# Five stack buffers and six weight slots in a decoder layer on eight cores

**Trace summary.** The page is one execution under the profiler, slowest core; times in us unless marked ns, Lnnn a source line. Parts: engine busy times, 40 slices in busy tenths (PEclk is TensorE's granted clock), DMA queues, the critical chain, the costliest instruction groups (busy, mean ns, idle before and its releaser), DMA issues.

```text
span 3467.5 us, 52143 instructions; the slowest of 8 cores (3451.3 to 3467.5 us)
## 1 busy us (share of the span) xinstructions
PE 3295.9 (95%) x18132; PEld 1561.3 (45%) x18459; DVE 1356.9 (39%) x2127; ACT 1237.6 (36%) x2014; POOL 486.9 (14%) x494
## 2 busy tenths in 40 slices
PE   4899799879999999999999999999999999999997
PEld 3444345334544454444544445444544445444453
DVE  3221454235431644234442444325443354424443
ACT  2111444234422553225522455215432255223541
POOL 0000000000000311014110131003110041101400
PEclk8999999989999999999999999999999999999999
DMA  9977999987764643555444653446435564446432
GB/s 204 215 170 137 198 231 198 212 231 223 192 200 176 210 166 123 188 180 200 156 150 154 215 190 135 163 169 217 158 132 191 165 220 148 146 161 214 164 139 75
DMA packets 103836, 617.10 MB, mean 178 GB/s; under 512 B 14240, under 2 KB 22688, under 8 KB 48544
## 3 DMA queue, kind: packets, MB, share of 16 engines
q1 hardware_dynamic: 82128, 522.24, 43.3%
q0 software_dynamic: 12240, 82.58, 15.6%
q10 hardware_dynamic: 9216, 8.92, 0.8%
HBM read 608.70 MB, written 87.56 MB: 201 GB/s over the span
## 4 chain that ended last, share of the span: by engine, by line
PE 81%; DMA 7%; ACT 4%; DVE 4%; issue 3%; POOL 0%; SPq 0%; DVEq 0%; another core or an unknown queue 0%; ACTq 0%; POOLq 0%
PE ps L690 52%; PE ps L769 14%; PE ps L801 3%; PE ps L832 3%; DMA sb_hid<-ascratch 3%; PE ps L928 2%; DMA sb_wslots<-wscratch 2%; DMA sb_wslots<-w_kv 1%; PE ps L735 1%; PE ps L745 1%; PE ps L703 1%; PE ps L706 1%; ACT sb_gv L1204 1%; ACT sb_sq L1052 1%; DMA wscratch<-sb_xg 1%
## 5 line engine op out<-in xcount | busy, mean ns | idle before, releaser
L690 PE MATMUL ps<-sb_xg,sb_wslots 128*128 128x512 bf16 x3510 | 776.3, 379 | 6.1 <-DVE sb_hid L1349 2.2
L690 PEld LDWEIGHTS ps<-sb_xg,sb_wslots 128*128 128x128 bf16 x3584 | 350.0, 98 | 425.0 <-issue 5.0
L769 PE MATMUL ps<-sb_hid,sb_wslots 128*128 128x512 bf16 x2415 | 533.3, 379 | 2.5
L690 PE MATMUL ps<-sb_gv,sb_wslots 128*128 128x512 bf16 x2302 | 509.5, 380 | 11.9 <-DVE sb_hid L1366 9.2
L690 PE MATMUL ps<-sb_xn,sb_wslots 128*128 128x512 bf16 (+1 forms) x1954 | 452.8, 377 | 30.9 <-DMA sb_wslots<-w_kv 16.7
L1349 DVE TENSOR_TENSOR sb_hid<-ps,sb_tmpf 128x512 bf16<-128x512 f32 x330 | 228.2, 692 | 581.4 <-PE ps L690 468.9
L769 PEld LDWEIGHTS ps<-sb_hid,sb_wslots 128*128 128x128 bf16 x2464 | 241.2, 98 | 290.6
L690 PEld LDWEIGHTS ps<-sb_gv,sb_wslots 128*128 128x128 bf16 x2352 | 230.3, 98 | 287.3 <-issue 11.8
L690 PEld LDWEIGHTS ps<-sb_xn,sb_wslots 128*128 128x128 bf16 x2016 | 191.2, 99 | 253.6 <-issue 59.2
L1052 ACT ACTIVATE sb_sq<-sb_hr 128x512 bf16<-128x512 f32 x320 | 196.0, 616 | 281.9 <-DVE sb_hr L1546 271.0
L690 PE MATMUL ps<-sb_hid,sb_wslots 128*128 128x512 bf16 x1251 | 291.2, 379 | 1.7
(11 more groups left out here) (164 smaller groups left out, 3211.2 us busy)
## 6 DMA issues: line engine op xcount, KB each, us to landing
sb_wslots<-wscratch SPq DMA_DIRECT2D x300, 1024.0 KB, 5.8
sb_wslots<-wscratch SPq DMA_DIRECT2D x100, 704.0 KB, 4.1
wscratch<-sb_wslots SPq DMA_DIRECT2D x42, 1024.0 KB, 19.1
sb_hid<-ascratch SPq DMA_DIRECT2D x256, 135.8 KB, 4.6
sb_wslots<-ffn_w_gu POOLq DMA_DIRECT2D x27, 1024.0 KB, 22.3
sb_wslots<-w_in POOLq DMA_DIRECT2D x18, 1024.0 KB, 12.9
sb_hr<-x SPq DMA_DIRECT2D x8, 2048.0 KB, 10.9
y<-sb_hr SPq DMA_DIRECT2D x8, 2048.0 KB, 8.9
```

The costliest lines, as they stand in the source:

```text
L690: ins = e.matmul(po[:, 0:n], wv[:, c, cc * P:(cc + 1) * P], src[:, c, 0:n], start=c == 0, stop=c == DC - 1)
L769: ins = e.matmul(po[:, :], wv[:, j, :], hid[:, j, :], start=j == 0, stop=j == FC - 1)
```

**Old kernel.**

- median of 3 executions: 3460.51 us (lowest 3459.6)
- profiled execution: 3469.07 us, span 3467.5 us
- span of the eight cores: 3451.3 to 3467.5 us
- TensorE busy: 3295.9 us, 95% of the span
- VectorE, ScalarE, GpSimd busy: 39%, 36%, 14%
- chain that ended last: PE 81%, DMA 7%, ACT 4%, DVE 4%, issue 3%
- `sb_wslots<-wscratch`, 1024 KB: 300 loads, 5.8 us to landing
- `sb_wslots<-ffn_w_gu`, 1024 KB: 27 casts, 22.3 us to landing
- `wscratch<-sb_wslots`, 1024 KB: 42 stores, 19.1 us to landing
- `sb_hid<-ascratch`, 135.8 KB: 256 stack transfers, 4.6 us to landing

**Task.**

```
h = x + 1/2 * SwiGLU_1(RMSNorm(x))
n = RMSNorm(h);  P = n @ W_in + b_in    # [A_value | A_gate | B_u | B_v | gate_A | gate_B]
  A: GLU -> causal depthwise conv (width 31) -> LayerNorm -> swish -> w_a_out
  B: GELU -> u, v -> LayerNorm(v) -> chunked (128) causal spatial gating -> w_b_out
  merged = (sigmoid(gate_A) * y_A + sigmoid(gate_B) * y_B) @ W_out
h = h + merged
h = h + CrossAttn(RMSNorm(h), RMSNorm(mem))   # 4 heads over 256 memory tokens
h = h + 1/2 * SwiGLU_2(RMSNorm(h))
y = RMSNorm(h)
```

**Change tried.**

`NST`, the number of stack buffers, goes from 3 to 5, and `NSLOT`, the number of weight slots, from 7 to 6. Three stack buffers stay in the rows of `hid` that are idle during the convolution; the other two get memory of their own. SyncE's program lists five stacks where it listed three, ahead of the next weights, and three behind them where it listed five. The weight positions in that program that are written with `NSLOT` move with it.

```diff
-NSLOT = 7
+NSLOT = 6
-NST = 3
+NST = 5
-    stack = hid[:, 8:24, :].rearrange("p a b -> p (a b)")[:, 0:NST * 4 * STW].rearrange(
-        "p (s g m) -> p s g m", s=NST, g=4)
+    stack3 = hid[:, 8:24, :].rearrange("p a b -> p (a b)")[:, 0:3 * 4 * STW].rearrange("p (s g m) -> p s g m", s=3, g=4)
+    stack2 = sb("stacks", [P, 2, 4, STW], BF16)
+
+    def stack(s):
+        return stack3[:, s, :, :] if s < 3 else stack2[:, s - 3, :, :]
...
-                    e.dma_start(out=stack[32 * j:32 * j + 32, s, :, :].rearrange("p g m -> p (g m)")[:, 0:4 * STW - 4],
+                    e.dma_start(out=stack(s)[32 * j:32 * j + 32, :, :].rearrange("p g m -> p (g m)")[:, 0:4 * STW - 4],
...
-        stacks(0, 0, 3)
+        stacks(0, 0, 5)
         weights(m0 + 7)
-        stacks(0, 3, 8)
+        stacks(0, 5, 8)
...
             weights(a0 + 2)
-            stacks(it, 0, 3)
+            stacks(it, 0, 5)
...
             weights(a0 + 6)
-            stacks(it, 3, 8)
+            stacks(it, 5, 8)
...
-                    ins = e.matmul(pc[32 * g:32 * g + 32, :], wc[:, g, s, :], stack[:, n % NST, g, 4 * s:4 * s + TT],
+                    ins = e.matmul(pc[32 * g:32 * g + 32, :], wc[:, g, s, :], stack(n % NST)[:, g, 4 * s:4 * s + TT],
```

**Effect.** Change in run time: +0.2%.

The changed kernel takes 1.002 times the time of before, 95% interval 1.0011 to 1.0028, over 20 executions of each: about 7 us slower (4 to 10), where 5 us faster was predicted. The medians of all 20 are 3472.18 us against 3464.45 us.

The account below looks back on a forecast made before the run. TensorE is busy for nearly all of the span, so only its waits can be won: 3460.5 us, minus 13 for earlier stacks, plus 8 for the lost slot, near 3455 us, range 3438 to 3473.

Parts of the forecast that it names:

- The place of the gain: First two tiles: all seven TensorE waits for stacks, 30.7 us, lie there; the common tile has nothing to gain.
- the removed wait: Tiles 0 and 1: five buffers issue stacks two convolutions sooner; upper bound about 20 us, 13 us counted as gain.
- 16.5 us of waits: Convolutions 3, 5, 6 of tile 0 and 3 of tile 1: waits of 1.1, 6.99, 3.24 and 5.10 us.
- 3.4 us of slow matmuls: Two convolutions after long waits: each takes 3.6 us instead of 1.91, at half clock; 3.4 us to win.
- the transfers had no room: Tile 0: DMA share 1.01 and 1.02, so earlier issue is not equally earlier landing; two thirds counted, 13 us.
- The price of the slot: Tiles 0 and 1: loads start one slot later; tile 1's start wait grows about 4.75 us, 3 us more; 8 us.
- The strongest way to the other side: Tiles 0 and 1: a slot's cast and store (22.3 and 19.1 us) outgrow six slots, TensorE waits several times; 3480 us.

**Why the prediction was wrong.**

**The main cause.** The wait that the five buffers remove in tile 0 returns some 30 to 90 us later in the same tile, because the landings of transfers, and not TensorE, set when the attention of tile 0 can begin. On the mean of eight cores TensorE needs 36.0 us for the convolutions of tile 0 where it needed 46.6, and 104.1 us from there to the attention's matmuls with the values where it needed 92.9: 10.6 us won, 11.2 us lost. With five buffers and all seven slots 8.2 us are won and 14.4 us lost (38.4 and 107.3 us), so the loss does not need the missing slot, and the time of the slowest core is unchanged (1.0007, 0.998 to 1.0035). With six of the casts ahead of the attention cut to half, in both kernels, the wait is gone and the gain stays: 93.3 us to the matmuls with the values, which begin 9.3 us ahead of those in the kernel before with the same cut. With the gain gone, the price of the lost slot is left: taken alone it makes the kernel slower by a ratio of 1.0049 (1.0032 to 1.0066), and together with the buffers by 1.002 (1.0011 to 1.0028).

The landings show it. Times in us from the end of the feed-forward that tiles 0 and 1 share, mean of eight cores, for the two kernels, the kernel before with six slots, the changed kernel with seven slots, and the changed kernel with the six casts halved:

| | before | changed | six slots alone | five buffers alone | changed, half casts |
|---|---|---|---|---|---|
| TensorE ends tile 0's convolutions | 99.2 | 85.5 | 98.0 | 89.9 | 87.9 |
| second cast for `w_a_out` lands | 137.0 | 139.7 | 142.0 | 135.6 | 127.9 |
| TensorE first uses it | 148.9 | 142.1 | 147.7 | 140.5 | 138.0 |
| last cast ahead of the attention lands | 151.0 | 154.1 | 156.5 | 150.4 | 135.1 |
| second half of the keys lands | 166.9 | 171.9 | 171.6 | 178.8 | 152.0 |
| attention's scores begin (they use the keys) | 176.1 | 172.5 | 175.2 | 179.3 | 165.3 |
| attention's matmuls with the values begin | 192.1 | 189.6 | 191.4 | 197.2 | 181.2 |

TensorE's own place varies by 14 us among the four with whole casts; the last cast lands within 6 us and does not follow it. Before, the second cast for `w_a_out` had landed 12 us ahead of its use, and the keys 9 us ahead of theirs. The changed kernel leaves the convolutions 14 us earlier and these two land 3 and 5 us later (with six slots alone both land 5 us later too), so TensorE waits for both: about 7 us at the casts for `w_a_out` and the gated projections, over 3 us at the keys. With five buffers and seven slots those casts are in time, the keys land 12 us later than before, and 11.6 us are lost ahead of the scores. The transfers were full before and with the change; stretches of core 3, before and changed (engines' busy us, granted clock, DMA share, GB/s):

```profile
450.00:500.00 50.00, 48.46 (x243) 22.47 (x242) 32.49 (x49) 20.81 (x27) 1.58 (x3) 1.00 1.01 210
```

```profile
450.00:500.00 50.00, 44.16 (x199) 19.10 (x198) 18.99 (x30) 14.13 (x21) 1.05 (x2) 0.93 1.01 213
```

The same share and the same rate, 1.01 at 210 and 213 GB/s, while TensorE is busy for 4.3 us less in the second. The Trainium skill, "DMA: Bandwidth & Descriptors", section "Issuing engines are not separate DMA queues", says that transfers issued from different engines run on the same 16 DMA engines and interleave. The traces agree: with five buffers alone TensorE runs ahead, the first cast of the next feed-forward is issued 8 us earlier (153.5 in place of 161.9 us), and the keys' two loads on the other queue, issued 2 and 4 us earlier than before, land 6 and 12 us later.

**The steps, one by one.**

*The place of the gain was right.* The prediction put all of the effect into the first two tiles and nothing into the others. The last six tiles agree between before and after to 0.5 us in sum, and the waits for stacks fell from 31.5 to 12.0 us a core in the first two.

*The step that failed: the removed wait was booked as time of the end.* The prediction summed 16.5 us of waits and 3.4 us of slow matmuls, saw that the transfers had no room (shares of 1.01 and 1.02), took one third off and booked the other 13 us as time of the whole kernel. With the buffers alone the kernel's time did not move (1.0007). The full share held on behind the convolution as well. Where transfers are full, it was not enough to ask how much earlier a stack lands; the question was what TensorE needs next from the same transfers, and with how much slack. In tile 0 that slack was 9 to 12 us and shrank as the landings came later, and a fixed discount of the local gain does not stand for that. The local gain in tile 0's convolutions, 10.6 us, was near the 13 us booked; in tile 1's, 49.0 and 48.4 us in two traces against 49.3 and 50.6, none stands out.

*The price of the slot was mis-sized.* It was put at 8 us for the slowest core; alone it is 17 us (11 to 23). The mean core loses only 3 us (3461.9 against 3458.8 us). The rest is spread: the slowest of eight stands 14.8 us above the mean, against 7.3 before. The mechanism was the predicted one, each cast starting a slot later: the ninth cast of `w_in` in tile 0 is issued 61.3 us after the shared feed-forward in place of 32.9, the first weights of tile 1 land at 322.3 in place of 316.7 us, and TensorE then waits for them up to 15.4 us, on seven of eight cores.

*The strongest way to the other side was half right.* It said that the cast and the store of a slot no longer fit into six slots, and named several waits in tiles 0 and 1 and 3480 us. The waits came, and six slots alone do take about that; with the five buffers beside them it is about 3467 us.

**What stays open.** The lost slot and the buffers cost 17 us and about 2 us alone and 7 us together. The interval of the buffers alone reaches from 7 us faster to 12 us slower, so whether the parts add up is not shown. In the traces the two together take less than six slots alone in tile 1's convolutions (49.0 and 48.4 against 52.9 us), but two traces of one kernel differ by some 4.5 us over tiles 0 and 1, so how the 7 us are divided between tile 1 and the spread of the cores was not settled. Nor is it shown how much of the keys' lateness is the full transfers and how much the order of SyncE's queue: the loads of the keys stand there behind the store of `w_out`, which waits for its cast. In the changed kernel TensorE had left the slot that the first of these loads reuses at 139.9 us, and the load was issued at 147.9, once that cast had landed (146.6). Halving the casts shortened both this hold and the transfers; the keys ahead of that store were not tried.

**What to carry to other kernels.**

Before a removed wait is booked, look whether the stretch behind it waits for the same resource: where the DMA share is 1.0 on both sides, as here, take the slack of the next landings, when each arrives and when it is used, as the bound of the gain. Halving the casts ahead of the next need kept the gain here; more buffers alone did not. On several cores the slowest one is the time, so a cost that falls on some cores at random weighs more than its mean.

**What the runs showed of the hardware.**

A cast from f32 takes more of the DMA engines than a copy of the same landed size. The queues of the changed kernel (packets, MB, share of 16 engines):

```profile
q1 hardware_dynamic: 82128, 522.24, 46.9%
q0 software_dynamic: 12240, 82.58, 15.3%
```

q0 carries GpSimd's casts, q1 SyncE's loads and stores. Per MB landed that is 0.185% of the span against 0.090%, about twice as much. From 360 to 540 us on core 3 of that kernel, where both ran side by side, a MB takes 6.2 against 3.0 us of the 16 engines. Cutting 3 MB of casts let the last of them land 19 us earlier (135.1 in place of 154.1 us). The time of one load tells of what else is in flight, and not only of its size: the keys' 1 MB took 25.44 us where the median load of that size takes 6.1.
